# Token-major retention norm and pre-opened expert sums in a two-layer mixer and expert kernel

### Which function is being tuned?

```python
def retention(q, k, v, g, cos, sin):
    ...
    o = (o_intra + o_cross).reshape(B, RET_HEADS, S, RET_DH)     # 4 heads of 128
    mu = o.mean(-1, keepdims=True)
    var = jnp.square(o - mu).mean(-1, keepdims=True)
    o = (o - mu) * lax.rsqrt(var + GN_EPS)
    o = o.transpose(0, 2, 1, 3).reshape(B, S, RET_W)
    return (jax.nn.silu(g.astype(f32)) * o).astype(q.dtype)

def token_mixer(...):
    h = x @ w_in                       # q, k, v, g, pool, conv, gelu, 3 x 1024 gates
    ...                                # three branches
    merged = gates[:, :, 0] * (branches[0] @ w_branch[0])
    for bi in range(1, N_BRANCH):
        merged = merged + gates[:, :, bi] * (branches[bi] @ w_branch[bi])
    return merged @ w_out

def reference(...):
    for l in range(DEPTH):
        m = token_mixer(x, ...)
        x = layer_norm(ALPHA * x + m, ln1_g[l], ln1_b[l])
        f = moe_ffn(x.reshape(B * S, D), ...)      # shared + routed
        x = layer_norm(ALPHA * x + f, ln2_g[l], ln2_b[l])
    return x
```

### What was edited?

- Retention: the matmul of scores with values is turned round, so that its output lies token-major. VectorE takes mean and variance of each head and token tile by its statistics instructions (8 and 8), ScalarE one small square root, VectorE one small reciprocal and eight scalings. Eight transposes on TensorE bring the result back channel-major. The four matmuls with the `mean` matrix per layer, two copies, two squares and two wide square roots of ScalarE, and two wide reciprocals and four more wide operations of VectorE are gone.
- Expert sums: ScalarE writes ALPHA x into the four PSUM banks before the shared expert's matmuls, which now add to them. At the end of a layer VectorE takes its statistics straight from the banks, and each tile of tokens is signalled by itself; 23 `warm` matmuls stand there instead of 31.
- ScalarE's program is written out for both layers instead of looped, without its dummy sigmoid at a layer's start; the first piece's high part of the second layer is made at the end of the first. VectorE's loop of two turns over q and k is written out too, and the last tap of the convolution stands inside it.
- The first transfer of expert weights (2 MB) is issued after the pieces of q, k and v, not before them.

```diff
-WARM_FIRST, WARM_BETWEEN, WARM_TURNED, WARM_SUM = 15, 2, 6, 31
+WARM_FIRST, WARM_BETWEEN, WARM_TURNED, WARM_SUM = 15, 2, 6, 23
...
# SyncE
-                up_load(0, 0, 0)
                 with sp.Fori(0, 2) as i:
                     for u in range(4):
                         piece(l, in_piece(l, Q0C + ...), P_QK + u, 4, i)
                 for u in range(4):
                     piece(l, in_piece(l, V0C + (u // 2) * CW, u % 2), P_V + u)
+                up_load(0, 0, 0)
                 for u in range(4):
                     piece(l, in_piece(l, G0C + (u // 2) * CW, u % 2), P_G + u)
...
# TensorE
                 def mix_values(h):
-                    v, to = val[:, :, h * P:(h + 1) * P], bank[6 + h // 2][:, (h % 2) * S:(h % 2 + 1) * S]
-                    nc.tensor.matmul(to, v[:, 0], decayed[:, h % 2, 0:S], start=h % 2 == 0, stop=False, skip_group_check=True)
-                    return nc.tensor.matmul(to[:, P:S], v[:, 1], decayed[:, h % 2, S:S + P], start=False, stop=True, skip_group_check=True)
+                    v, d = val[:, :, h * P:(h + 1) * P], decayed[:, h % 2]
+                    to = [bank[6 + t][:, h * P:(h + 1) * P] for t in range(T)]
+                    nc.tensor.matmul(to[0], d[:, 0:P], v[:, 0], start=True, stop=True, skip_group_check=True)
+                    nc.tensor.matmul(to[1], d[:, P:S], v[:, 0], start=True, stop=False, skip_group_check=True)
+                    return nc.tensor.matmul(to[1], d[:, S:S + P], v[:, 1], start=False, stop=True, skip_group_check=True)
...
-                for pair in range(2):
-                    pe.wait_ge(o_sb.sem, o_sb(l, pair + 1))
-                    nc.tensor.matmul(bank[4 + pair][:, :], tb("mean"), ret[:, pair], start=True, stop=True).then_inc(mean_ps.sem, 1)
...
                 for v in range(4):
                     gates_chunk(0, v, br_hi[:, 0], br_lo[:, 0], 0)
-                    if v < 2:
-                        pe.wait_ge(o_sq.sem, o_sq(l, v + 1))
-                        nc.tensor.matmul(bank[6 + v][:, :], tb("mean"), (tmp1, tmp2)[v][:], start=True, stop=True).then_inc(var_ps.sem, 1)
+                    if v == 2:
+                        pe.wait_ge(o_unit.sem, o_unit(l, 8))
+                        for h in range(H):
+                            for t in range(T):
+                                mm = nc.tensor.transpose(bank[4 + h // 2][:, (h % 2) * S + t * P:(h % 2) * S + (t + 1) * P], ret[:, t, h * P:(h + 1) * P], ident)
+                        mm.then_inc(o_turned.sem, 1)
...
                 def shared_down():
+                    pe.wait_ge(opened.sem, opened(l, 4))
...
-                                                 shw2[:, j, half * 512:(half + 1) * 512], start=j == 0, stop=False, skip_group_check=True)
+                                                 shw2[:, j, half * 512:(half + 1) * 512], start=False, stop=False, skip_group_check=True)
...
-                for i in range(1, 4):
-                    pe.wait_ge(y_lo_done, 16 * b_last + 13 + i)
-                    mm = add(i)
-                    if i > 1:
-                        mm.then_inc(added[i - 2], 1)
+                pe.wait_ge(y_lo_done, 16 * b_last + 14)
+                add(1)
+                pe.wait_ge(y_lo_done, 16 * b_last + 15)
+                add(2, (0,))
+                pe.wait_ge(y_lo_done, 16 * b_last + 16)
+                add(3, (0,)).then_inc(added[0], 1)
+                add(2, (1,))
+                add(3, (1,)).then_inc(added[1], 1)
                 warm(WARM_SUM, ident, 4)
...
# ScalarE
-            with act.Fori(0, DEPTH) as l:
+            for l in range(DEPTH):
                 act.wait_ge(start_dve, 4)
-                act.wait_ge(table_loaded.sem, table_loaded(l, 0))
-                nc.scalar.activation(scratch[:], eps[:, 0:1], ACT.Sigmoid).then_inc(table_loaded.sem, 1)
-                hi_part(l, 0)
+                if l == 0:
+                    hi_part(l, 0)
...
+                def open_sums(t):
+                    for half in range(2):
+                        nc.scalar.activation(bank[2 * t + half][:, :], x_tok[:, t, half * 512:(half + 1) * 512], ACT.Copy, scale=ALPHA).then_inc(opened.sem, 1)
+                open_sums(0)
...
-                act.wait_ge(ln.sem, ln(l, 18))
-                nc.scalar.activation(sd[:], mv[:, :, 1], ACT.Sqrt, bias=eps[:, 0:1]).then_inc(ln_sd.sem, 1)
+                for t in range(T):
+                    act.wait_ge(ln.sem, ln(l, (15, 18)[t]))
+                    nc.scalar.activation(sd[:, t:t + 1], mv[:, t, 1:2], ACT.Sqrt, bias=eps[:, 0:1]).then_inc(ln_sd.sem, 1)
+                    if t == 0 and l + 1 < DEPTH:
+                        hi_part(l + 1, 0)
...
# VectorE
+            def sum_norm(l):
+                def spread(t, first):
+                    dve.wait_ge(added[t], l + 1)
+                    for half in range(2):
+                        v_.bn_stats(stats[:, t, half], bank[2 * t + half][:, :]).then_inc(ln.sem, 1)
+                    wait_alone(dve, ln, l, first + 2)
+                    v_.bn_aggr(mv[:, t], stats[:, t, 0:2].rearrange("p a b -> p (a b)")).then_inc(ln.sem, 1)
+                def scale(t, first):
+                    for half in range(2):
+                        z = slice(half * 512, (half + 1) * 512)
+                        ins = v_.scalar_tensor_tensor(x_tok[:, t, z], bank[2 * t + half][:, :], mv[:, t, 0:1], lnp2[:, 0, z], ALU.subtract, ALU.mult)
...
-                    for k in ((1,), (2, 3))[u]:
+                    for k in (1, 2)[u:u + 1]:
                         conv_tap(k)
...
-                with dve.Fori(0, 2) as i:
+                for i in range(2):
...
+                        if u + 2 * i == 1:
+                            conv_tap(3)
...
+                dve.wait_ge(o_ps.sem, o_ps(l, 2))
+                for t in range(T):
+                    for h in range(H):
+                        v_.bn_stats(o_st[:, t * H + h], bank[6 + t][:, h * P:(h + 1) * P]).then_inc(o_stats.sem, 1)
+                wait_alone(dve, o_stats, l, 8)
+                for i in range(T * H):
+                    v_.bn_aggr(o_mv[:, i], o_st[:, i]).then_inc(o_stats.sem, 1)
...
-                for half in range(2):
-                    dve.wait_ge(added[half], l + 1)
-                    for t in range(T):
-                        z = x_tok[:, t, half * 512:(half + 1) * 512]
-                        ins = v_.scalar_tensor_tensor(z, z, ALPHA, bank[2 * t + half][:, :], ALU.mult, ALU.add)
-                    ins.then_inc(route.sem, 1)
-                    dve.wait_ge(route.sem, route(l, 46 + half))
-                    for t in range(T):
-                        v_.bn_stats(stats[:, t, half], x_tok[:, t, half * 512:(half + 1) * 512]).then_inc(ln.sem, 1)
-                norm(l)
+                sum_norm(l)
```

More of the change, by code:

```diff
@@ L152, in trunk @@
         eps = keep("eps", [2])
-        scratch = keep("scratch", [1])
         rounds_i = keep("rounds_i", [1], I32)
@@ L206, in trunk @@
         tmp2 = keep("tmp2", [2 * S])
+        o_st = tmp1[:, 0:48].rearrange("p (a b) -> p a b", b=6)
+        o_mv = tmp1[:, 48:64].rearrange("p (a b) -> p a b", b=2)
+        o_rs = tmp1[:, 64:72]
         sg = keep("sg", [2 * S])
@@ L285, in trunk @@
         g_sg = sig("g_sg", 2)
-        sc_ps, decayed_done, o_ps, o_sb, mean_ps = sig("sc_ps", 4), sig("decayed_done", 4), sig("o_ps", 2), sig("o_sb", 2), sig("mean_ps", 2)
-        o_dev, o_sq, var_ps, o_sd, o_norm = sig("o_dev", 2), sig("o_sq", 2), sig("var_ps", 2), sig("o_sd", 2), sig("o_norm", 6)
+        sc_ps, decayed_done, o_ps = sig("sc_ps", 4), sig("decayed_done", 4), sig("o_ps", 2)
+        o_stats, o_sd, o_rstd, o_unit, o_turned, o_norm = sig("o_stats", 16), sig("o_sd", 1), sig("o_rstd", 1), sig("o_unit", 8), sig("o_turned", 1), sig("o_norm", 2)
         gates_sg, merge_done = sig("gates_sg", 24), sig("merge_done", 12)
         m_hi_done, m_lo_done, first_tile, out_added = sig("m_hi_done", 4), sig("m_lo_done", 4), sig("first_tile", 1), sig("out_added", 4)
-        ln, ln_sd = sig("ln", 23, 3), sig("ln_sd", 3)
+        ln, ln_sd = sig("ln", 24, 4), sig("ln_sd", 4)
         xt2_ps, xt2_dve, xt2_act, tok_hi, tok_lo = sig("xt2_ps", 4), sig("xt2_dve", 2), sig("xt2_act", 2), sig("tok_hi", 2), sig("tok_lo", 2)
         logit_ps, sig_t, biased_t, sc_tok_ps = sig("logit_ps", 1, 1), sig("sig_t", 1), sig("biased_t", 1), sig("sc_tok_ps", 1)
-        route, rank_ps = sig("route", 47), sig("rank_ps", 1)
+        route, rank_ps = sig("route", 45), sig("rank_ps", 1)
         rounds_ready = sig("rounds_ready", 1)
@@ L305, in trunk @@
         y_ps, y_hi_done, y_lo_done = plain("y_ps"), plain("y_hi_done"), plain("y_lo_done")
-        added = [plain("added_left"), plain("added_right")]
-        table_loaded = sig("table_loaded", 1, 1)
+        added, opened = [plain("added_first"), plain("added_second")], sig("opened", 4)
         passed = {eng: plain(f"passed_{i}") for i, eng in enumerate((nc.sync, nc.tensor, nc.scalar, nc.gpsimd, nc.vector))}
@@ L473, in _ @@
```

(75 more changed lines are left out.)

### What does the profiler show before the change?

How to read it: one execution, slowest core, us unless ns; L and a number is a source line. 1 busy time by engine, 2 the same in 40 slices (tenths; PEclk the granted TensorE clock), 3 DMA queues, 4 the chain that set the end, 5 groups by cost and what they waited for, 6 DMA issues and landing times.

```text
span 1476.9 us, 23074 instructions
## 1 busy us (share of the span) xinstructions
PE 1455.2 (99%) x8767; PEld 948.7 (64%) x8767; DVE 612.6 (41%) x933; ACT 426.0 (29%) x614; POOL 277.1 (19%) x214
## 2 busy tenths in 40 slices
PE   9999999999999999999999999999999999999998
PEld 8899997445544544454599999974454455445545
DVE  5877546222322232232458774462223222322324
ACT  4375552111211121112144754421112112111211
POOL 5753441000000000000066544310000000000000
PEclk9999999999999999999999999999999999999999
DMA  8666765899999999999575658558999999999993
GB/s 290 215 212 192 244 227 199 345 418 420 421 422 422 422 422 422 422 421 420 226 260 177 233 168 295 194 213 351 422 421 421 422 422 422 422 422 422 421 421 138
DMA packets 131640, 496.62 MB, mean 336 GB/s; under 512 B 6129, under 2 KB 74986, under 8 KB 81898
## 3 DMA queue, kind: packets, MB, share of 16 engines
q1 hardware_dynamic: 131544, 495.60, 85.4%
q10 hardware_dynamic: 18, 0.01, 0.0%
HBM read 494.53 MB, written 1.05 MB: 336 GB/s over the span
## 4 chain that ended last, share of the span: by engine, by line
PE 86%; issue 6%; DVE 3%; DMA 3%; POOL 1%; ACT 0%; SPq 0%; DVEq 0%; POOLq 0%; ACTq 0%
PE bank L755 29%; PE bank L765 14%; PE bank L789 8%; PE bank L737 7%; PE bank L483 7%; PE bank L485 7%; PE bank L484 7%; DMA raw<-in_w_in_dram 3%; PE bank L694 1%; PE bank L721 1%; PE bank L775 1%; PE bank L780 1%; POOL wlo L335 1%; PE bank L688 0%; PE bank L590 0%
## 5 line engine op out<-in xcount | busy, mean ns | idle before, releaser
L755 PE MATMUL bank<-weights,xg 128*64 128x512 f32 x2048 | 445.0, 593 | 0.0
L755 PEld LDWEIGHTS bank<-weights,xg 128*64 128x64 f32 x2048 | 147.0, 137 | 291.4 <-issue 291.2
L765 PE MATMUL bank<-weights,m_ht 128*64 128x512 f32 x1024 | 227.2, 596 | 0.7 <-ACT m_ht L1009 0.7
L483 PE MATMUL bank<-xs_hi,wlo 128*128 128x256 f32 x768 | 218.1, 284 | 6.7 <-POOL wlo L335 4.2
L484 PE MATMUL bank<-xs_lo,whi 128*128 128x256 f32 x768 | 214.4, 279 | 0.0
L485 PE MATMUL bank<-xs_hi,whi 128*128 128x256 f32 x768 | 214.2, 279 | 0.0
L335 POOL TENSOR_TENSOR wlo<-raw,whi 128x1024 fp32r<-128x1024 f32 x70 | 175.3, 2505 | 182.0 <-ACT whi L855 179.0
L855 ACT ACTIVATE whi<-raw 128x1024 fp32r<-128x1024 f32 x144 | 150.2, 1059 | 155.8 <-PE bank L485 81.8
L1146 POOL TENSOR_TENSOR pick_w<-pick,weight 128x224 f32<-128x224 f32 x64 | 34.6, 561 | 851.1 <-PE bank L780 834.4
L1554 DVE TENSOR_TENSOR m_t<-bank,m_sg 128x256 f32<-128x256 f32 x64 | 27.2, 425 | 356.3 <-ACT m_sg L1005 356.3
L1549 DVE SCALAR_TENSOR_TENSOR y_lo<-bank,slot_gate,y_hi 128x512 fp32r<-128x512 f32 x128 | 96.1, 751 | 166.8 <-ACT y_hi L1013 166.8
(11 more groups left out here) (247 smaller groups left out, 1759.0 us busy)
## 6 DMA issues: line engine op xcount, KB each, us to landing
weights<-in_exp_w_dram SPq DMA_DIRECT2D x192, 2048.0 KB, 18.5
raw<-in_w_in_dram SPq DMA_DIRECT2D x104, 512.0 KB, 4.8
raw<-in_w_branch_dram SPq DMA_DIRECT2D x24, 512.0 KB, 4.7
raw<-in_w_out_dram SPq DMA_DIRECT2D x16, 512.0 KB, 3.8
shw<-in_sh_w_dram SPq DMA_DIRECT2D x6, 1024.0 KB, 5.0
lnp<-in_ln_g_dram SPq DMA_DIRECT2D x4, 512.0 KB, 7.1
lnp<-in_ln_b_dram SPq DMA_DIRECT2D x4, 512.0 KB, 8.7
tab<-in_tables_dram SPq DMA_DIRECT2D x2, 766.0 KB, 8.1
```

Of the source, the lines that this page charges most:

```text
L483: nc.tensor.matmul(o, a_lo, b_hi, start=start, stop=False, skip_group_check=True)
L755: mm = nc.tensor.matmul(bank[UP_BANK[X]][64 * e:64 * e + 64, :], xg[:, k, 2 * X + e], slots[n % SLOTS][:, :, e, k * FE:(k + 1) * FE], star ...
L765: mm = nc.tensor.matmul(bank[Y_BANK[i]][64 * e:64 * e + 64, :], m_ht[:, X, j, 64 * e:64 * e + 64], slots[n % SLOTS][:, X, e, j * D + half ...
```

### How fast was the old version?

| | us |
|---|---|
| median of 3 runs | 1478.35 (1476.98 to 1478.89) |
| the profiled execution | 1478.76, span 1476.9 |
| TensorE busy | 1455.2 (99%) |
| VectorE, ScalarE, GpSimd busy | 612.6, 426.0, 277.1 |
| granted TensorE clock, mean | 0.996 of full speed |
| first layer's steps of experts end, second layer's end | about 731, 1464 |

### What happened to the run time?

Run time went up by 0.66%.

The kernel became slower: 1489.25 us (median of 5 runs, 1484.82 to 1489.83) against 1478.35 us (5 runs, 1476.98 to 1479.31). The ratio is 1.0066, with a 95% interval of 1.0052 to 1.0079. The profiled execution has a span of 1487.9 us, 11.0 us more than before.

What follows compares the result with a forecast made beforehand. The prediction took TensorE, busy for 99% of the span, to bound the kernel, with its idle time at the seams. Its terms, 6 + 5 + 4 = 15 us, gave 1463.5 us, with a range of 1456 to 1470 us.

Steps and rivals of the forecast that it cites:

- Step one: Start of the mixer: moving the 2 MB transfer behind q, k and v gains 3 us per layer, 6 us in all.
- Step two: Retention: eight transposes replace four `mean` matmuls, gaining 2.3 us or more per layer, about 5 us in all.
- Step three: Final chain and layer seam: VectorE's additions go, 2.6 us each layer; TensorE gains 1.8 us; together about 4 us.
- The other side: Moved 2 MB delays g and gates 5.4 us per layer, longer ScalarE fetch, late retention: about 1483 us; slower chance 0.02.

### Why was the prediction wrong?

**The main cause** of the slower time is two side effects that the sum left out. The change put the last tap of the convolution, 3.69 us of VectorE, right in front of a low part that TensorE needs; with this tap alone put back the kernel took 1479.5 us, 9.75 us less than the 1489.25 us of the changed kernel. And it deleted a tensor of four bytes per partition, `scratch`, which moved the weights' ring and all that follows by 32 bytes and made TensorE's products slower; with the 32 bytes alone put back it took 1484.1 us, 5.2 us less. With both it took 1474.0 us, 5.0 us less than the kernel before. The changed kernel ran beside the kernel before at 1478.35 us and the three others beside it at 1479.06 us, so the differences to the changed kernel are good to about 1 us. The wanted part of the change gains 5 us here (7.1 us between two kernels that both have the 32 bytes gone and the old tap) where 15 us were forecast, and the two side effects cost 15.2 us.

**Step one: the start of the mixer was to gain 6 us.** The prediction said that 2 MB of expert weights hold up a piece of w_in, that TensorE loses 3.3 us per layer by it, and that the pieces would come in time with the transfer moved and VectorE would keep up. This is the step that failed. Moving the transfer did free the DMA: the two pieces behind it had taken 12.0 and 12.2 us in the first layer, and took 6.8 and 7.1 us in the changed kernel. But TensorE's wait then ended on VectorE. The rows that the prediction read end at 784 us; in the stretch behind them, and at the same place of the first layer, VectorE was busy for all of the 8 us in the kernel before:

```profile
784.00:792.00 8.00, 7.23 (x58) 7.03 (x58) 8.00 (x10) 2.83 (x3) 5.14 (x4) 0.95 0.42 132
48.00:56.00 8.00, 8.00 (x60) 8.00 (x60) 8.00 (x9) 3.19 (x4) 6.92 (x6) 0.81 0.49 146
```

What the transfer cost is seen between two kernels with the 32 bytes gone and the tap in its old place. With the old order of transfers the two pieces took 11.3 and 11.6 us, with the new one and VectorE's loop written out 6.2 and 6.4 us. TensorE's longest pause in this stretch of the first layer is the same in both, and VectorE's low part ends it (first the old order, then the new):

```profile
58.48 0.39 PE L483 MATMUL bank<-xs_hi,wlo 128*128 128x256 f32 x1 [2.18 <-DVE wlo L335]
```

```profile
58.52 0.58 PE L484 MATMUL bank<-xs_hi,wlo 128*128 128x256 f32 x1 [2.17 <-DVE wlo L336]
```

The stretch from the first x product to the convolution's took 62.2 and 60.7 us with the old order, and 62.1 and 60.3 us with the new one: a gain of 0.2 us per layer instead of 3.

In the changed kernel this stretch even got 7.2 and 5.9 us longer. The change put four operations of 3.69 us together in front of the low part of the next piece. This low part then ran beside a subtraction of GpSimd and took 3.40 us instead of 1.22; TensorE paused from 68.5 to 74.2 us, and its mean granted clock was 0.59 in the stretch from 72 to 80 us.

That VectorE's low part stretches fits the Trainium skill's page "SBUF — State Buffer", section "Who interferes with whom": a VectorE instruction with two inputs in SBUF contends with a GpSimd instruction that reads SBUF, and the ports that they share are an exclusive lock. The trace agrees: GpSimd's subtraction ran from 70.69 to 73.03 us, VectorE's operation began at 70.71 and ended 1.08 us after it.

**Step two: retention was to gain 5 us.** The prediction counted 3.5 us per layer for four `mean` matmuls that go and at most 1.2 us for eight transposes that come. Both prices hold. From the first `mean` matmul to the second product behind it, less one usual distance, it is 1.8 us for two together and 0.87 us for each of the others, and for the transposes 0.87 us. Yet between kernels with equal places of operands the gain was 1.9 us per layer, 3.7 in all. The gates' stretch, which loses two matmuls and gets the transposes, became 0.8 us shorter, as the prices say; the stretch up to the branches, which loses the 1.8 us, only 1.0. There TensorE now waits 0.33 to 0.45 us for a low part of GpSimd, and goes on 0.6 to 0.7 us later. In the traces this goes back to ScalarE's table load of 1.28 us: it used to run ahead of the wait for the convolution's product, and now runs behind it, so that ScalarE's first gate of the recurrence starts 3.27 us after that product instead of 1.92, and GpSimd's low part 1.1 us later. The six kernels with ScalarE's program in a loop have the first order, without such a wait; the four with it written out have the second, with one in each layer. The load was not moved by itself, so this cause is read from the traces and not tested.

**Step three: the sum and the normalization were to gain about 4 us.** In the changed kernel this was so. From the last sum to the first x product of the next layer the time went from 14.6 to 12.7 us, and at the end from 10.3 to 8.3 us: 3.9 us. But with both side effects taken back the profiled execution had 16.0 us at the seam between the layers, with an idle time of 4.26 us of TensorE that no engine ended, so there the seam's share was lost again. Why stays open.

**What no step had: the place of the operands.** The prediction took the remaining products to cost the same as before. They did not. A chunk of 48 products of x took 5.35 us before and 5.56 us after, at full clock and with no wait between. With the kernel before and nothing but its later operands moved by 32 bytes, the chunk took 5.56 us and the kernel 7.5 us more. The cause is one deleted line, `scratch = keep("scratch", [1])`, which the diff above leaves out; that diff shows only the removed operation that wrote to this tensor.

**The other side.** The prediction's way to a slower time was the moved transfer holding up the pieces of g and the gates, the fetching of a longer ScalarE program, and a late retention result. The gates' stretch has no pause in the kernel after, so neither the transfer nor the retention result stopped TensorE there. ScalarE did come late once per layer, by the table load told above, for 0.6 to 0.7 us. The 1483 us that this way gave was passed by the two side effects.

### What carries over to other kernels?

Before counting a gain from a removed wait, look at which engine would end the wait next: an engine with 8.00 us busy of 8 leaves nothing to be had, and any operation put ahead of its next delivery goes straight into TensorE's time. When tensors are placed by hand, deleting or resizing a small one moves all that follow; keep the places fixed (a pad of the same size) while something else is measured, and compare the distance of starts of equal products between two traces as a routine. Kernels that differ only in a pad are a cheap control. When an engine's program is rewritten, compare also where its table loads stand against its waits.

### What did the runs show of the hardware?

The distance between the stationary and the moving operand in SBUF changes how fast float32r products of 128x128 by 256 columns follow each other, at an unchanged granted clock. In the kernel before, the high part of x starts at byte 24,704 of each partition and the weights' ring at 118,720. With this distance of 94,016 bytes a chunk of 48 products takes 5.35 us (113.8 ns each). With 32 bytes less it takes 5.56 us (118.3 ns), with 32 more 5.58, with 64 more 5.59, and with 128 more 5.54. With both operands moved by 64 it takes 5.35 again. The whole kernel costs 5 to 9 us more in each of the slow cases. What in the chip makes this so was not shown. Nor is the distance everything: two rhythms can occur with one set of addresses. In the second layer of the kernel before some pieces ran at 117.8 ns too, from a single transpose at 755.9 us on, through a pause of 2.3 us at 778.5, until a pause of 1.1 us at 790.8, and went back to 113.5 ns after it, with the same instructions and addresses as in the first layer, where they ran at 113.5 ns. In the kernel with both operands moved by 64, the first 34 us of the first layer ran at 117.8 ns, and its start took 61.5 us against 59.8. So a start of a mixer with this distance can differ by 1.7 us between two single profiles; with the 32 bytes gone all these pieces ran at 118.3 ns.

A long pause of TensorE costs its own length and then the clock. In the stretch from 72 to 80 us, in which the pause of 5.7 us ended, the mean granted clock was 0.59 of 2.4 GHz, and the products that followed the pause started 0.21 us apart, instead of 0.12 before it. The Trainium skill's page "TensorE: Matmul & The Clock Gate", section "What's actually happening", says that TensorE's clock has two levels, 1.2 and 2.4 GHz, and falls when the engine is idle. The trace agrees: the granted clock was 1.00 from 68.5 to 73.5 us, by which time TensorE had stood still for 4.8 us, and 0.50, which is 1.2 GHz, in the last 0.6 us of the pause and behind it.
